# A hybrid attention encoder layer on eight cores: the first megabytes loaded whole, and the small constants loaded later

## The edit

The first x block and unit 0 were loaded in four parts of 256 KB each, interleaved, with the three small bias inputs among them. Now each is one transfer of 1 MB, and the bias inputs follow x block 1. The load of the skewed bias moves from behind unit 9 to behind unit 23, cos from behind unit 11 to 16, sin to 17, the q and k gains from 12 to 18, sinks and the validity row from 16 to 23, h from 13 to 30, p and two gains from 18 to 31. The own tokens' mean square is no longer summed from h by ScalarE: PE picks it from `x_ms` with an identity matmul, inside the last group of query units.

```diff
--- before.py
+++ after.py
@@ -224,7 +224,7 @@
         bank = ctx.enter_context(nc.psum_tensor("bank", [P, 8, COLS], f32))
 
         slot_in = [sem(f"slot_in{s}") for s in range(SLOTS)]
-        first_x_in, first_w_in = ([sem(f"first_{a}_in{b}") for b in range(CB)] for a in "xw")
+        first_x_in, first_w_in = ([sem(f"first_{a}_in")] for a in "xw")
         last_in = [sem(f"last_in{b}") for b in range(CB)]
         consts_in = {n: sem(f"{n}_in") for n in ("ident", "attn_g", "rope", "qk_g", "sinks", "bias_parts", "valid", "p", "later_g",
                                                  "h", "final_g", "ple_g")}
@@ -314,13 +314,10 @@
 
             sp.dma_start(ident[:, :], c_ident).then_inc(consts_in["ident"], 16)
             sp.dma_start(norm_g[:, 0, :], attn_norm_g).then_inc(consts_in["attn_g"], 16)
-            for k in range(CB):
-                part = slice(k * P, (k + 1) * P)
-                sp.dma_start(raw[:, 0, :].rearrange("p (t c) -> p t c", t=TT)[:, :, part], x_v[:, :, part]).then_inc(first_x_in[k], 16)
-                sp.dma_start(raw_of(0)[:, cols(k)], weights[0, :, cols(k)]).then_inc(first_w_in[k], 16)
-                if k == 1:
-                    load_bias_parts()
+            sp.dma_start(raw[:, 0, :].rearrange("p (t c) -> p t c", t=TT), x_v[:, :, cols(0)]).then_inc(first_x_in[0], 16)
+            sp.dma_start(raw_of(0), weights[0]).then_inc(first_w_in[0], 16)
             load_x(1)
+            load_bias_parts()
             late = min(u for u in range(U_OUT, UNITS) if BEFORE[u] and BEFORE[u][1] >= ATTENTION_DONE)
             for u in range(1, UNITS - 1):
                 load(u)
@@ -328,20 +325,20 @@
                     load_x(u // 5 + 1)
                 if u == 7:
                     store_bias()
-                if u == 9:
-                    load_bias()
-                if u == 11:
+                if u == 16:
                     sp.dma_start(cos[:, :, :], c_cos.rearrange("(t p) c -> p t c", p=P)).then_inc(consts_in["rope"], 16)
+                if u == 17:
                     sp.dma_start(sin[:, :, :], c_sin.rearrange("(t p) c -> p t c", p=P)).then_inc(consts_in["rope"], 16)
-                if u == 12:
+                if u == 18:
                     sp.dma_start(qk_gain[:, 0, :], q_norm_g.to_broadcast([P, HD])).then_inc(consts_in["qk_g"], 16)
                     sp.dma_start(qk_gain[:, 1, :], k_norm_g.to_broadcast([P, HD])).then_inc(consts_in["qk_g"], 16)
-                if u == 13:
-                    load_folded(h, x[OWN0:OWN0 + TOK, :], "h")
-                if u == 16:
+                if u == U_OUT - 1:
+                    load_bias()
                     sp.dma_start(sinks[:, :], sink_logits.to_broadcast([P, HEADS])).then_inc(consts_in["sinks"], 16)
                     sp.dma_start(valid[:, :], c_valid.to_broadcast([P, BAND])).then_inc(consts_in["valid"], 16)
-                if u == 18:
+                if u == U_OUT + 6:
+                    load_folded(h, x[OWN0:OWN0 + TOK, :], "h")
+                if u == U_OUT + 7:
                     sp.dma_start(p_tok[:, :], p).then_inc(consts_in["p"], 16)
                     sp.dma_start(norm_g[:, 1, :], mlp_norm_g).then_inc(consts_in["later_g"], 16)
                     sp.dma_start(norm_g[:, 2, :], gate_norm_g).then_inc(consts_in["later_g"], 16)
@@ -423,7 +420,7 @@
 
             def transpose_x(k):
                 if k < CB:
-                    pe.wait_ge(first_x_in[k], 16)
+                    pe.wait_ge(first_x_in[0], 16)
                 elif k % CB == 0:
                     pe.wait_ge(slot_in[k // CB], 16)
                 if k >= 2:
@@ -474,12 +471,18 @@
                     transpose_x(k + 2)
                 if k == KT - 1:
                     pe.wait_ge(xt_done, KT)
-                    norm_sum(N_X, 1)
                 if k % GROUPS == GROUPS - 1:
                     for n in range(k - GROUPS + 1, k + 1):
                         if n == k:
                             pe.wait_ge(xt_done, k + 1)
                         unit(q_unit(n), B_Q, xt[:, n, OWN0:OWN0 + TOK], n == 0, n == KT - 1)
+                        if n == KT - 3:
+
+                            pe.wait_ge(x_mean, 1)
+                            for s in range(2):
+                                last = pe.matmul(bank[rows(s), B_NORM, 0:1], ident[:, 0:TOK], x_ms[:, OWN0 // P:OWN0 // P + 1],
+                                                 start=True, stop=True)
+                            last.then_inc(norm_mm, 1)
 
             def transpose_ka():
                 pe.wait_ge(norm_mean, N_X + 1)
@@ -608,7 +611,7 @@
                     unit(up_unit(c) + k, B_UP, act_a[:, k, :], k == 0, k == KT - 1)
                     if c == 0 and k == FB // 2:
                         pe.wait_ge(p_ready, 1)
-                        norm_sum(N_MLP, 2)
+                        norm_sum(N_MLP, 1)
                 if c == 0:
                     pe.wait_ge(norm_mean, N_MLP + 1)
                     for k in range(D_PLE // P):
@@ -624,7 +627,7 @@
                         pe.wait_ge(hid_ready, 2 * c + 1 + (k >= FB // 2))
                     unit(down_unit(c) + k, B_DOWN, act_b[:, k, :], c == 0 and k == 0, c == CHUNKS - 1 and k == KT - 1)
                     if c == 0 and k == FB:
-                        norm_sum(N_PLE, 3)
+                        norm_sum(N_PLE, 2)
 
             transpose_h(2)
             for k in range(KT - 1):
@@ -632,13 +635,13 @@
                     pe.wait_ge(m_ready, 3 + (k >= FB // 2))
                 unit(U_GATE + k, B_UP, act_a[:, k, :], k == 0, False)
                 if k == FB // 2:
-                    norm_sum(N_GATE, 4)
+                    norm_sum(N_GATE, 3)
             for b in (0, 2, 1, 3):
                 pe.wait_ge(last_in[b], 16)
                 last = pe.matmul(bank[rows(b // 2), B_UP[b % 2], :], act_a[:, KT - 1, :], raw_of(UNITS - 1)[:, cols(b)], start=False, stop=True)
                 if b >= 2:
                     last.then_inc(gate_mm, 1)
-            norm_sum(N_FINAL, 6)
+            norm_sum(N_FINAL, 5)
 
         @block.scalar
         def _(act):
@@ -652,7 +655,7 @@
                 act.activation(x_hi[:, s % X_RING, 0:w], xt[:, k, 0:w], ACT.Copy).then_inc(x_hi_done, 1)
                 u = kv_unit(s)
                 if u == 0:
-                    act.wait_ge(first_w_in[s], 16)
+                    act.wait_ge(first_w_in[0], 16)
                 elif s % GROUPS == 0:
                     act.wait_ge(slot_in[SLOT[u]], FILL[u])
                 act.activation(w_hi[:, s % W_RING, :], raw_of(u)[:, cols(s % GROUPS)], ACT.Copy).then_inc(w_hi_done, 1)
@@ -662,9 +665,6 @@
             act.wait_ge(consts_in["attn_g"], 16)
             for k in range(KT):
                 halves_of(k)
-                if k == KT - 3:
-                    act.wait_ge(consts_in["h"], 32)
-                    act.activation(junk[:, :], h[:, :], ACT.Square, accum_out=sumsq[:, N_X, 0:1]).then_inc(h_squared, 1)
                 if k % CB == CB - 1:
                     b = k // CB
                     for t in range(TT):
@@ -857,7 +857,8 @@
                 dve.wait_ge(norm_mm, which + 1)
                 dve.tensor_scalar(ms[:, which:which + 1], bank[:, B_NORM, 0:1], 1.0 / D, EPS, ALU.mult, ALU.add).then_inc(norm_mean, 1)
 
-            folded_mean(N_X)
+            dve.wait_ge(norm_mm, N_X + 1)
+            dve.tensor_copy(ms[:, N_X:N_X + 1], bank[:, B_NORM, 0:1]).then_inc(norm_mean, 1)
 
             dve.wait_ge(x_normed, 1)
             dve.wait_ge(kv_step, KT)
```

## The computation

```python
u = rmsnorm(h, attn_norm_g[i])
proj = u @ w_in[i]
qa, ka, va, qb, kb, vb = jnp.split(proj, splits, axis=-1)
oa = global_axial_attention(...)   # 8 heads, 2 kv heads, per-head rmsnorm of q and k, rotary
ob = window_sink_attention(...)    # 8 heads, 2 kv heads, |i-j| <= 128, T5 bias, sink logit
h = h + jnp.concatenate([oa, ob], axis=-1) @ w_out[i]
m = rmsnorm(h, mlp_norm_g[i])
h = h + jnp.square(jax.nn.relu(m @ w_up[i])) @ w_down[i]
e = rmsnorm(p[i] @ ple_w[i], ple_norm_g[i])
gate = jax.nn.sigmoid(rmsnorm(h, gate_norm_g[i]) @ w_gate[i])
h = h + gate * e
...
return rmsnorm(h, final_norm_g)
```

## Baseline

| | |
|---|---|
| time, median of 3 (lowest to highest) | 641.79 us (640.47 to 643.65) |
| the profiled execution: its time, span of its slowest core | 643.08 us, 641.3 us |
| spans of the eight cores | 629.7 to 641.3 us |
| busy: PE, PEld, DVE, ACT, POOL | 487.0, 197.2, 96.4, 86.9, 17.4 us |
| DMA: moved, mean rate | 203.55 MB, 317 GB/s |
| chain that ended last, by engine | DMA 58%, PE 21%, DVE 1%, ACT 1% |

### Its profile

One profiled execution on the slowest core, in us unless ns is written; L12 is line 12 of the kernel. 1 busy time (PEld: TensorE's weight loads), 2 busy tenths in 40 slices (PEclk: granted clock), 3 DMA queues, 4 the chain that ended last, 5 costly groups with the idle time before them and its releaser, 6 DMA issues.

```text
span 641.3 us, 4911 instructions; the slowest of 8 cores (629.7 to 641.3 us)
## 1 busy us (share of the span) xinstructions
PE 487.0 (76%) x2018; PEld 197.2 (31%) x2018; DVE 96.4 (15%) x176; ACT 86.9 (14%) x208; POOL 17.4 (3%) x23
## 2 busy tenths in 40 slices
PE   8999979799999999866667666666666667666763
PEld 4464555588343333211112111112111112112111
DVE  4242256663401000000000000000000000001002
ACT  3241335472310002000000000001000001001002
POOL 0000222100000000000000000000000000000001
PEclk9998898889888889899999999999999999999897
DMA  7999999974899999999999999999999999999981
GB/s 171 344 331 288 268 358 343 340 272 190 250 331 323 342 339 349 346 348 332 338 346 345 344 346 326 345 342 347 346 336 333 344 347 349 346 323 343 343 300 39
DMA packets 35126, 203.55 MB, mean 317 GB/s; under 512 B 4144, under 2 KB 8304, under 8 KB 11552
## 3 DMA queue, kind: packets, MB, share of 16 engines
q1 hardware_dynamic: 34944, 202.98, 93.8%
q10 hardware_dynamic: 160, 0.26, 0.1%
HBM read 202.68 MB, written 0.54 MB: 317 GB/s over the span
## 4 chain that ended last, share of the span: by engine, by line
DMA 58%; PE 21%; DVE 1%; ACT 1%; issue 0%; POOL 0%; SPq 0%; POOLq 0%; DVEq 0%; ACTq 0%
DMA raw<-in_weights 37%; PE bank L421 13%; DMA raw_late<-in_weights 11%; DMA raw_last<-in_weights 10%; PE bank L443 1%; PE bank L446 1%; PE bank L449 1%; PE bank L542 1%; PE bank L523 1%; PE bank L531 1%; PE bank L500 0%; SPq L289 0%; PE bank L533 0%; ACT junk L692 0%; POOL q_rstd L406 0%
## 5 line engine op out<-in xcount | busy, mean ns | idle before, releaser
L421 PE MATMUL bank<-raw,act_b 128*64 128x512 f32 x416 | 105.0, 632 | 36.6 <-DMA raw<-in_weights 35.7
L421 PE MATMUL bank<-raw,act_a 128*64 128x512 f32 x368 | 91.0, 623 | 36.9 <-DMA raw<-in_weights 36.6
L421 PE MATMUL bank<-raw_late,act_a 128*64 128x512 f32 x200 | 50.6, 630 | 24.7 <-DMA raw_late<-in_weights 24.4
L421 PEld LDWEIGHTS bank<-raw,act_b 128*64 128x64 f32 x416 | 28.0, 141 | 104.5 <-issue 62.2
L421 PE MATMUL bank<-raw_late,act_b 128*64 128x512 f32 x176 | 43.1, 615 | 16.8 <-DMA raw_late<-in_weights 16.8
L421 PEld LDWEIGHTS bank<-raw,act_a 128*64 128x64 f32 x368 | 24.2, 140 | 102.0 <-DMA raw<-in_weights 63.6
L1020 DVE TENSOR_SCALAR y<-bank,rstd 128x512 f32<-128x512 f32 x4 | 3.0, 750 | 289.3 <-PE bank L421 289.3
L792 ACT ACTIVATE y<-bank,rstd 128x512 f32<-128x512 f32 x4 | 2.8, 688 | 313.8 <-PE bank L421 313.8
L443 PE MATMUL bank<-w_hi,x_hi 128*128 128x512 f32 x112 | 35.8, 438 | 5.5 <-ACT w_hi L658 5.5
L421 PE MATMUL bank<-raw,xt 128*64 128x512 f32 x128 | 34.4, 688 | 3.8 <-DMA raw<-in_weights 3.8
L446 PE MATMUL bank<-w_lo,x_hi 128*128 128x512 f32 x112 | 32.7, 410 | 0.8 <-DVE w_lo L834 0.8
(11 more groups left out here) (137 smaller groups left out, 258.5 us busy)
## 6 DMA issues: line engine op xcount, KB each, us to landing
raw<-in_weights SPq DMA_DIRECT2D x122, 1024.0 KB, 32.8
raw_late<-in_weights SPq DMA_DIRECT2D x48, 1024.0 KB, 33.3
raw_last<-in_weights SPq DMA_DIRECT2D x14, 1024.0 KB, 33.2
raw<-in_x SPq DMA_DIRECT2D x3, 1024.0 KB, 15.2
raw<-in_weights SPq DMA_DIRECT2D x8, 256.0 KB, 14.9
raw<-in_x SPq DMA_DIRECT2D x4, 256.0 KB, 5.6
bias<-bias_scratch SPq DMA_DIRECT2D x2, 384.0 KB, 9.2
h<-in_x SPq DMA_DIRECT2D x2, 256.0 KB, 13.4
```

The source lines that it names most:

```text
L421: last = pe.matmul(bank[rows(b // 2), banks[b % 2], :], act, raw_of(u)[:, cols(b)], start=start, stop=stop)
```

## Expected

Bound by the weight stream from about 200 us, before that by PE with the vector engines freeing slots. The slot-bound stretch starts about 2 us later: 641.8 + 2 is 643.8 us; predicted 643.5 us, 80% range 637.5 to 648.

## On the chip

Change in run time: +2.4%.

The changed kernel took 657.04 us (653.82 to 658.65), the kernel before 641.13 us (639.9 to 643.65): ratio 1.0237, 95% interval 1.0186 to 1.0288, slower by 2.4%. The profiled execution's slowest core spans 652.0 us, where before it was 641.3.

A forecast was written before the change was run, and what follows sets the result against it.

The forecast's parts named there:

- what counts is when PE enters the stretch in which its band steps free the slots: 135 to 160 us: PE sets when slots free; bytes moved in front of it only change 11 us of idle DMA.
- whole first transfers would put the stream some 5 us ahead: At the start, which moved 159 GB/s in small pieces: whole transfers put the weight stream some 5 us ahead.
- the first pass would end about 7 us earlier: Before 100 us: PE's weight waits, 3.8 us direct and 5.5 us through w_hi, mostly vanish; pass ends about 7 us earlier.
- a first key step only 1 us later: At the kernel's start: the first key step itself begins about 1 us later with whole transfers.
- GpSimd's order turns the gain into a wait: x_rstd follows the bias add, done at 102.6 instead of 99.5 us; PE's gained 7 us become a wait.
- The sum's terms behind the landing: On GpSimd after the late rows land: 3.51 us of bias add and 1.04 us of root until x_rstd is done.
- the late rows land at about 98 us: Bias and validity row behind 28 1 MB transfers and rotary constants: 91 us, plus 2.5 start and about 4 short rows.
- about 1 us of the delay would be absorbed ahead of the query transposes: VectorE's chain from x_rstd to the query transposes at 121.09 us moves with x_rstd, absorbing about 1 us.

## Afterwards

### Why the prediction was wrong

The main cause of the 16 us: the change loads the skewed bias, the sinks and the validity row behind unit 23, and GpSimd, which works in order, waits for them ahead of the reciprocal root that scales the first pass's keys and values (`x_rstd`, "the root" from here on). The sinks landed at 108.3 us, the root was done at 113.2 instead of 99.5 us, PE stood idle for 18.4 us with its query units finished at 99.8, and the band's steps (keys and values of the nearby tokens, behind the first pass; the end of each sets free slots for the weight stream) began at 118.2 instead of 106.3 us. Two runs show it from both sides: with GpSimd computing the roots first and every load left as the change has it, the kernel took 635.3 us; with those loads alone put behind unit 23 in the kernel before, it took 658.5 us.

- **That what counts is when PE enters the stretch in which its band steps free the slots: right.** Over eight kernels, the two compared and six variants, the span follows the band's start: 23.7 us from the earliest start to the latest, which lie 25.3 us apart. The stream after 200 us ran at 339 against 341 GB/s with a DMA share of 1.00 in both, so what is lost before it isn't made up. The Trainium skill, "DMA: Bandwidth & Descriptors", section "Specifications", puts the limit of HBM at about 358 GB/s for a core. The steady 339 to 341 lie just under it, but the changed kernel's slowest core moved 423 GB/s in 108 to 114 us, while its die's other cores moved 399 to 416, so for such a short stretch the figure is no ceiling.
- **That whole first transfers would put the stream some 5 us ahead and the first pass would end about 7 us earlier: right in its number, wrong in its cause.** The query units ended at 99.8 against 106.3 us, and the direct waits for weights vanished. But with the first loads alone made whole in the kernel before, the query units ended at 105.6 us; with the first loads alone put back in four parts in the changed kernel, they ended at 98.0 us. So nearly all of the 6.5 us came with the rest of the change, which takes small loads and h out of the first pass's stream; from which of its parts wasn't divided. The changed kernel's stream was 0.86 MB ahead at 20 us (250 against 207 GB/s), which is 2.5 us at 341 GB/s and not 5; the first 10 us moved 177 GB/s in whole transfers and 159 in parts. The waits were misread a little too: of the 5.5 us that PE waited for the high half of the weights in the kernel before, 1.2 lie behind 100 us. That the total came out right was luck. The prediction's small step, a first key step only 1 us later, missed too: it started at 13.04 instead of 9.78 us, and its three parts ran at 1.9 to 2.0 us where before they took 1.1 to 1.2, with a mean granted clock of 0.54 in 10 to 20 us, mostly the 1.2 GHz level, after PE had waited 2.3 us for x and 1.8 us for the first high half of the weights. This cost nothing that shows at the end: with the whole first loads alone the kernel took 641.1 us against 641.4.
- **That GpSimd's order turns the gain into a wait, since the root comes only after the bias add: right, and the main cause.** The sum's terms behind the landing held too: 3.42 us of add and 1.04 us of root were measured for 3.51 and 1.04.
- **That the late rows land at about 98 us: wrong, and this is the step that failed.** The prediction took 31.1 MB at 341 GB/s, 91 us, plus 2.5 us of start and 4 us for short rows. The sinks landed at 108.3 us. With that landing the same sum gives 112.8 us for the root and 13 us of delay instead of 3, so some 654 us with the 1 us absorbed; the measured median was 657.0. The changed kernel's busy time by stretch shows where the 10 us went; the last two columns are DMA share and GB/s:

```profile
0.00:13.00 13.00, 7.80 (x24) 3.18 (x24) 2.45 (x10) 2.75 (x4) 0.31 (x5) 0.84 0.69 204
13.00:26.00 13.00, 12.96 (x45) 9.63 (x46) 6.11 (x10) 3.78 (x7) 0.00 (x0) 0.76 1.03 339
26.00:39.00 13.00, 13.00 (x60) 6.69 (x59) 5.14 (x8) 4.43 (x12) 0.00 (x0) 0.93 1.00 342
39.00:52.00 13.00, 13.00 (x66) 10.18 (x66) 5.53 (x8) 5.59 (x14) 0.00 (x0) 0.98 1.00 338
52.00:65.00 13.00, 13.00 (x59) 7.28 (x56) 4.62 (x7) 2.62 (x5) 0.00 (x0) 0.93 1.00 328
65.00:78.00 13.00, 13.00 (x64) 7.53 (x63) 6.20 (x10) 5.91 (x14) 0.00 (x0) 0.97 0.98 310
78.00:91.00 13.00, 12.37 (x56) 9.06 (x53) 5.63 (x8) 4.76 (x12) 4.51 (x6) 0.95 0.89 262
91.00:104.00 13.00, 8.83 (x44) 3.35 (x42) 0.29 (x2) 0.00 (x0) 0.09 (x1) 1.00 1.01 276
104.00:117.00 13.00, 0.00 (x0) 0.00 (x0) 3.09 (x9) 3.73 (x20) 5.29 (x5) 0.52 1.03 339
```

  Over all 108.3 us the rate was 298 GB/s: 32.3 MB, which at 341 GB/s take 94.6 us. So 13.7 us were lost: 5.2 in the first 13 us (204 GB/s), where the prediction had allowed 2.5; 1.7 in 52 to 78 us; 3.0 in 78 to 96 us (284 GB/s); and 3.6 from 96 us to the landing (240 GB/s), with 0.2 in between. The last three are 8.3 us, where it had allowed 4. And 32.3 MB are 1.2 MB more than the 31.1 that stand ahead of the rows and in them: later loads moved meanwhile, 3.4 us at 341 GB/s, for which the prediction had no term. The strip over 60 to 115 us, 40 slices of 1.4 us, shows the end of it:

```profile
GB/s 316 316 322 334 334 262 268 328 291 292 352 342 314 223 290 227 185 221 241 334 316 316 286 352 363 328 258 277 208 232 256 186 225 208 303 417 423 429 417 352
```

  From 98 to 107 us it stays at 186 to 256 GB/s and is above 400 GB/s right behind the landing. In 103.7 to 108.3 us, 342 of the 434 packets had under 2 KB, and the other 92 had 8 KB or more; in 108.3 to 112 us only 22 of 214 had under 2 KB. So the short rows (1.5 KB each, of bias and validity row) were still passing up to the landing, with rows of weights in between. The same is seen with the small loads four units earlier (248 GB/s in 90 to 95 us, 416 in 95 to 96, sinks landed at 95.6) and with them put behind unit 23 in the kernel before (190 GB/s in 104 to 109 us, 421 in 114 to 115, sinks landed at 114.7). All eight cores slow down together in 96 to 107 us (217 to 290 GB/s), so what of it is the short rows' own cost and what is contention stays open. The Trainium skill, "DMA: Bandwidth & Descriptors", section "Why a DMA increments its semaphore by 16 and not by 1", says that one transfer runs on up to 16 engines "that finish independently" and is done only with the last of them. The traces agree in that later bytes move before an earlier transfer is complete; they don't show the engines one by one, so that this is the reason is argued and not shown.
- **That about 1 us of the delay would be absorbed ahead of the query transposes: wrong, by that 1 us.** The transposes of the queries moved by 13.7 us (121.09 to 134.76), as much as the root (99.5 to 113.2), with 2.76 us of wait ahead of them where before it was 2.60. So nothing is absorbed up to there. Behind it the two profiled executions differ by 10.7 us only, but that of the changed kernel (653.82 us) was the shortest of its four, and the medians differ by 15.9, so whether anything was absorbed or added later stays open.

The range's upper end, 648 us, lies 4.5 us above the forecast, which leaves less room for a late landing than the 10 us by which it was off.

### What to carry to other kernels

Before moving a load later, list every engine that waits for it and read on in that engine's program: the price is paid by what stands behind the wait, here a 1 us root which needed none of the delayed data. With the wait moved (the order on GpSimd turned) the same loads went with a gain of 0.9% instead of a loss of 2.4%. A forecast of when a small load lands deep in a busy queue takes the measured rate of each stretch, not the steady one, and adds the bytes of later loads that move before it is complete, here 1.2 MB; where the slack is smaller than the error of that estimate, the forecast's range has to hold both outcomes.

### What the runs showed of the hardware

- A transfer of 4 KB took 28.0 us from issue to landing behind large ones: the sinks in the changed kernel (18.6 us in the kernel before). Its issue alone held SyncE for 7.08 us, against 0.67 us in the kernel before, where the same instruction was issued at 68.5 us.
- DMA share doesn't tell the rate: in the changed kernel 96 to 108.3 us had a share of 1.02 at 240 GB/s, while the short rows passed, and 108 to 114 us had 1.02 at 423.
- After 18.4 us without work PE's first band step was slow: its first two parts took 1.62 and 1.48 us, where those of the next step took 0.86 and 0.85; the granted clock was 0.50 from 106 to 116 us, the 1.2 GHz level, and 0.67 over 115 to 125 us.
